# Five small products with a constant operand in each of the last seven expert steps

### What is the reference?

```python
def block(args):
    xb, eb, gb = args
    a = jnp.einsum('nd,nkd->nk', xb, u_tab[eb])
    return jnp.einsum('nk,nkd->nd', gb * jax.nn.gelu(a, approximate=False), v_tab[eb])
...
x = x + g2[:, None] * _peer(h2, ...)
return _rmsnorm(x, final_g)
```

### What does the change do?

From step 57 on, five products stand ahead of each step's own four. Each has `half_sum` (128x128) as weights and its first 64 columns as data, and writes 64 columns of `end_bank[1]`, which nothing reads or writes any more by then. They wait for nothing and signal nothing.

```diff
@@ -79,6 +79,7 @@
 SLOTS = PAIRS * P_TOPK
 APART = 2
 WHOLE = SLOTS - APART
+WARM_STEPS, WARM_PARTS = 7, 5
@@ -1577,6 +1578,9 @@
                     if n == G2_STEP + 2 * KB - 1:
                         ins.then_inc(S("end_rows"), 1)
+                if n >= SLOTS - WARM_STEPS:
+                    for k in range(WARM_PARTS):
+                        mm(end_bank[1][:, 0:OWN], half_sum[:, :], half_sum[:, 0:OWN], start=True, stop=True)
                 add_experts(n)
```

### What does the profiler show before the change?

How to read it: one execution, slowest core, us unless ns; L and a number is a source line. 1 busy time by engine, 2 the same in 40 slices (tenths; PEclk the granted TensorE clock), 3 DMA queues, 4 the chain that set the end, 5 groups by cost and what they waited for, 6 DMA issues and landing times.

```text
span 395.6 us, 4533 instructions; the slowest of 8 cores (381.0 to 395.6 us)
## 1 busy us (share of the span) xinstructions
PE 292.4 (74%) x1531; PEld 179.6 (45%) x1531; DVE 237.6 (60%) x554; ACT 147.7 (37%) x370; POOL 107.5 (27%) x109
## 2 busy tenths in 40 slices
PE   5979997799979999999671777519746075466554
PEld 1656763646756668678541422215222042222222
DVE  2689883965898713358759444694346953444342
ACT  3433224273955615012553332333233242222233
POOL 2000001404497100003860734306322053231000
PEclk9989999956987859999966759968965576555556
DMA  7999999999970396898999999999999999999991
GB/s 204 354 336 312 326 338 303 308 311 327 331 274 2 98 370 145 256 323 281 296 326 343 340 346 341 342 340 340 311 335 338 347 337 345 335 334 331 326 317 41
DMA packets 22491, 117.82 MB, mean 298 GB/s; under 512 B 3522, under 2 KB 3522, under 8 KB 12994
## 3 DMA queue, kind: packets, MB, share of 16 engines
q0 software_dynamic: 9504, 67.11, 50.5%
q1 hardware_dynamic: 12818, 50.35, 39.2%
q10 hardware_dynamic: 146, 0.07, 0.1%
HBM read 117.26 MB, written 0.26 MB: 297 GB/s over the span
## 4 chain that ended last, share of the span: by engine, by line
DMA 37%; PE 33%; DVE 15%; ACT 5%; POOL 5%; issue 4%; POOLq 0%; SPq 0%; DVEq 0%; ACTq 0%
DMA ring<-in_experts,expert 17%; DMA ring<-in_experts,half_row 8%; DMA ring_more<-in_experts,expert 7%; PE bank L1552 5%; PE bank L1209 3%; DMA wv_raw<-in_w_v 3%; PE bank L1211 3%; PE bank L1210 3%; PE bank L1407 2%; POOL taps L508 2%; PE bank L1394 2%; DMA x<-in_x 2%; DVE ada_early L818 2%; PE bank L1378 2%; PE bank L1276 2%
## 5 line engine op out<-in xcount | busy, mean ns | idle before, releaser
L1552 PE MATMUL bank<-ring,diag 128*64 128x256 f32 x352 | 68.8, 532 | 51.9 <-ACT diag L792 51.0
L1178 DVE CUSTOM_DVE_ANT_0 dot_junk<-ring,h_tok 128x1024 f32<-128x1024 f32 x44 | 53.4, 1226 | 57.9 <-DMA ring<-in_experts,expert 56.0
L561 POOL DMA_INDIRECT ring<-in_experts,expert x42 | 45.8, 1090 | 109.4 <-PE bank L1552 58.2
L1552 PEld LDWEIGHTS bank<-ring,diag 128*64 128x64 f32 x352 | 35.4, 186 | 88.2 <-issue 85.5
L1552 PE MATMUL bank<-ring_more,diag 128*64 128x256 f32 x160 | 34.0, 552 | 28.3 <-ACT diag L792 28.3
L788 ACT ACTIVATE gelu<-dots 128x1 f32<-128x1 f32 x64 | 12.8, 200 | 91.4 <-DVE dots L1178 91.4
L1178 DVE CUSTOM_DVE_ANT_0 dot_junk<-ring_more,h_tok 128x1024 f32<-128x1024 f32 x20 | 24.3, 1224 | 28.4 <-DMA ring_more<-in_experts,expert 28.2
L1552 PEld LDWEIGHTS bank<-ring_more,diag 128*64 128x64 f32 x160 | 16.4, 192 | 46.4 <-issue 45.2
L500 POOL TENSOR_TENSOR wv_lo<-wv_raw,wv_hi 128x512 fp32r<-128x512 f32 x8 | 13.2, 1661 | 69.8 <-DVE hs_lo L873 64.2
L561 POOL DMA_INDIRECT ring_more<-in_experts,expert x20 | 21.8, 1089 | 35.2 <-PE bank L1552 33.5
L792 ACT ACTIVATE diag<-half_sum,coef 128x64 f32<-128x64 f32 x64 | 22.3, 348 | 11.3 <-PE bank L1552 9.5
(11 more groups left out here) (290 smaller groups left out, 521.0 us busy)
## 6 DMA issues: line engine op xcount, KB each, us to landing
ada_raw<-in_ada SPq DMA_DIRECT2D x18, 512.0 KB, 11.9
wa_raw<-in_w_a SPq DMA_DIRECT2D x8, 896.0 KB, 10.1
ada_early<-in_ada SPq DMA_DIRECT2D x12, 512.0 KB, 14.5
wqo_raw<-in_w_qo SPq DMA_DIRECT2D x8, 512.0 KB, 10.9
wout<-in_wout SPq DMA_DIRECT2D x4, 1024.0 KB, 12.3
wq<-in_wq SPq DMA_DIRECT2D x4, 1024.0 KB, 10.2
wg<-in_g SPq DMA_DIRECT2D x4, 1024.0 KB
ada_wide<-in_ada SPq DMA_DIRECT2D x3, 1024.0 KB, 10.3
```

The lines of the kernel that those rows point to most:

```text
L561: pool.indirect_dma_start(out=ring_slot(n), out_offset=None, in_=experts, in_offset=bass.IndirectOffsetOnAxis(ap=expert[:, pair, k:k + 1], ...
L1178: V.tensor_tensor_reduce(out=dot_junk[:, n % 2, :], in0=ring_slot(n)[:, 0:D], in1=h2_tok[:, :], scale=1.0, scalar=0.0, op0=ALU.mult, op1=A ...
L1552: ins = mm(y_bank[k][below(half), 0:D // 4], diag[:, n % 2, :], v[:, c], start=(n == 0), stop=(n == SLOTS - 1))
```

### How long did it take before?

| | us |
|---|---|
| median of 3 runs | 397.95 (394.17 to 398.31) |
| the profiled execution | 397.44 |
| its span on the slowest core | 395.6 |
| spans of the 8 cores | 381.0 to 395.6 |
| busy in that span: TensorE | 292.4 (74%) |
| VectorE / ScalarE / GpSimd | 237.6 / 147.7 / 107.5 |

### What did the forecast say?

The prediction took transfers of expert rows as the bound. At the end, two full-clock steps plus five products (2.18 + 1.4 = 3.6 us) replace 3.27 us, so 397.95 + 0.3 = 398.2 us, range 395.0 to 401.5 us.

### Faster or slower?

New time over old: 1.0267, so slower.

The kernel with the change takes 408.64 us (median of 4 runs, 406.29 to 409.26) against 398.13 us (4 runs) before: ratio 1.0267, interval 1.0196 to 1.0337. It is 10.5 us slower. The profiled execution took 409.26 us, its span on the slowest core, core 0, is 407.4 us; the eight spans are 389.2 to 407.4 us.

A forecast was written before the change was run, and what follows sets the result against it.

The forecast's parts named there:

- The limit in this stretch: In the last steps, transfers of expert rows bound the kernel; TensorE idles about 1.2 us per step, at a 3.2 us pace.
- No gap in TensorE's work from the first added product on: From 369.1 us on, the five products ahead of each step's four leave TensorE without a gap.
- The clock rises after 4 to 6 us of that: After some 4 to 6 us of gapless TensorE work the clock rises, as it did in 268 to 272 us.
- The price of the products: Five added products of 64 columns ahead of a step cost 1.4 us at the full clock, 2.1 us at the half clock.
- The strongest way to a slower kernel: Clock stays at 0.50, TensorE limits from 369.1 us on, seven times 1.98 + 2.1 us: 406.2 us; slower by over 1%: 0.10.
- Once the clock is up it holds, and gain and price cancel: Full clock to the end; last two steps 2.18 us plus 1.4 us for five products, against 3.27 us: 0.3 us more.

### Why was the prediction wrong?

**The limit in this stretch: right.** It said that the transfers bound the steps and that TensorE had about 1.2 us of slack in each step of 3.2 us. With two added products in each step in place of five, the second-to-last step still waited 0.81 us for its half rows.

**No gap in TensorE's work from the first added product on: right.** TensorE is busy 4.00 us of every 4 us.

**The clock rises after 4 to 6 us of that: wrong, and this is the step that failed.** It made "busy without a gap" out of one stretch before the change in which the clock rose (268 to 272 us, 4.00 busy, clock 0.81), and took it as enough for any products. The products of that stretch have 256 and 512 columns. With the change TensorE worked for 30 us without a gap at a granted clock of 0.50. The main cause of the 10.5 us is this: five products of 64 columns, each behind a load of 128x128 weights, take 2.33 us from start to start at the 1.2 GHz level, where the clock stayed. A step then takes 4.24 us against arrivals every 3.2 us, and TensorE, whose order is fixed, falls behind by about 1 us a step. At the end VectorE waits 13.2 us for it in place of 3.1 us. Busy time is not what differs where the clock does rise. With 128 columns in each of the five products and nothing else changed, the five took 2.50 us at first, then the clock went to 1.00 on all eight cores, and the kernel took 395.6 us beside 395.5 us of the kernel before. With one product of 512 columns in place of the five it went to 1.00 as well, and the kernel took 394.4 us. With random numbers in place of the constant, and 64 columns, it stayed at 0.50, and the kernel took 406.3 us. With two products of 64 columns in a step it came up on all eight cores and fell again on five, and the kernel took 397.3 us. So the loss is shown to come from five products of 64 columns at the lower clock; which property of the mix keeps the clock there stays open.

The trace before the change held a counterexample, on the very line from which the prediction took its price at the half clock. It was read for its price and not for why it was at the half clock. The columns are the length of the stretch, the busy us and records of TensorE, its weight loads, VectorE, ScalarE and GpSimd, then the granted clock, the transfers' share and GB/s:

```profile
132.00:136.00 4.00, 3.37 (x11) 1.26 (x10) 3.44 (x10) 3.77 (x7) 0.00 (x0) 1.00 0.18 37
136.00:138.00 2.00, 2.00 (x13) 2.00 (x13) 0.72 (x3) 1.46 (x5) 0.42 (x1) 0.59 1.03 338
138.00:140.00 2.00, 2.00 (x12) 2.00 (x11) 0.69 (x1) 0.00 (x0) 0.00 (x0) 0.50 1.04 320
140.00:142.00 2.00, 2.00 (x11) 2.00 (x11) 0.00 (x0) 0.00 (x0) 0.00 (x0) 0.50 0.92 299
...
144.00:148.00 4.00, 4.00 (x34) 1.65 (x26) 0.00 (x0) 1.10 (x3) 0.00 (x0) 0.67 1.00 393
```

These are the stretches of the kernel before around its 32 records of 64 columns with 128x128 weights (135.8 to 142.3 us). TensorE has no gap in them. Its clock falls from 1.00 to 0.50 about 0.6 us after their start, so what ran before them may have a part in the fall, and it stays at 0.50 to their end; it rises again in 144 to 148 us, when products of 256 columns with 32 columns of weights follow. The Trainium skill, page "TensorE: Matmul & The Clock Gate", section "What's actually happening", says that the clock is set by "how busy the PE has been recently" and that activity releases the throttle. Taken as the profile's busy time, that is how this prediction reasoned; this case's traces do not agree, with TensorE 4.00 us of 4 busy at 0.50 for 30 us, and the measurement decides.

**The price of the products: a little low.** The prediction took 2.1 us for five at the half clock; measured are 2.33 us from start to start. The 32 records that it divided began at the full clock (0.59 in 136 to 138 us is a mean of both levels), which explains a part at most. The difference over seven steps is 1.6 us. The prediction had also worked out the case in which the clock stays at 0.50, at 406.2 us; with the 1.6 us it comes to 407.8 us, near the 408.64 us. The strongest way to a slower kernel was thus the one that happened, and it was given only one chance in ten.

**Once the clock is up it holds, and gain and price cancel: not reached by the change, right where the clock did rise.** With one product of 512 columns in each step the clock stayed at 1.00 to the end with TensorE 2.93 us of 4 busy. The last two steps and the product between them took 385.14 + 1.08 - 383.07 = 3.15 us, against 3.27 us before. The ratio was 0.9958 (0.9917 to 0.9998): a raised clock buys next to nothing here, as the end waits for the last half rows. With five products of 128 columns the ratio was 0.9982 (0.9940 to 1.0023). With two of 64 columns in a step the clock did not hold: on five of the eight cores it came up and fell again. The price of five products of 64 columns at the full clock, 1.4 us in the prediction, no run measured, as they never had it. Two of them took 0.59 us there from start to start, which makes 1.5 us for five as an estimate. The 2.18 us that the prediction took for two steps at the full clock began at the lower one (mean 0.88 over them). With the clock up throughout they take 1.01 + 1.08 = 2.09 us, so its sum was 0.1 us high there.

### What carries over to other kernels?

Before adding work to keep TensorE's clock up, look in the trace for a stretch with the same shape of product and read the granted clock over it, at its start and its end; a stretch of other products that is just as busy does not answer it, as the clock rose in one such stretch here and stayed down in another. Work the sum at the lower clock too: filler that does not fit into the idle time at that level becomes the limit of an engine with a fixed order, and the backlog of all steps is paid at the end. And ask what the higher clock would buy: with the filler that did raise it, the kernel stayed within 1% of the one before, because transfers set its end.

### What did the runs show of the hardware?

- TensorE worked without a gap for 30 us at a clock of 0.50, on all eight cores, when its work was the steps' own products and five of 64 columns between them. With 128 columns in each of the five, at nearly the same busy time (2.50 in place of 2.40 us), the clock was at 1.00 within 4 us on all eight cores.
- The price of a 64-column product with 128x128 weights in float32 was almost that of a 128-column one: 2.40 against 2.50 us for five at 1.2 GHz. A single product of 512 columns took 2.08 us at the same clock.
- It is not the shape alone: in 172 to 178 us of the kernel before, records of 64 and 65 columns with such weights ran for 5 us at 1.00 with no fall, while in 136 to 142 us the clock fell early in a run of 32 of them and stayed down. What tells these two apart was not tried and stays open.
- With two products of 64 columns per step the clock was not steady: on the slowest core it was at 1.00 in 370 to 374 us and at 0.50 from 378 us to the end. It came up at some time on all eight cores and fell again before the end of the steps on five. On the slowest core of the kernel before, the last two steps had brought it up by themselves (0.50 before 388 us, 1.00 from 389 us), though not on every core: on two of the eight it stayed at 0.50.
- A lower clock behind the last step did not show in the time. The two small sums behind the last step were busy for 1.32 us at 0.50 (two added products in a step) and for 0.76 us at 1.00 (the kernel before), but from the last step to the end of the span were 5.9 and 6.1 us.
